# The order of output product, norm and first score in the first pass of an encoder block kernel

## The diff under test

For the first pass the list of jobs is written out anew. The lead tile's two output products and its norm come first, then the other tile's first output product, then the lead's turns, its first query product and first score. The other tile's second output product and its norm follow behind that score, and the rest of the query products after them. The other tile's output products read the scaled weights in the ring, so VectorE no longer multiplies their results by the gate, the two output blocks are free for query weights sooner, and the store of the scaled weights and the first gather of v take new places or waits.

```diff
--- before.py
+++ after.py
@@ -1365,6 +1365,22 @@
                     jobs.append(("score", *order[i - 2]))
             return jobs
 
+        def prepare_first(tiles):
+
+            lead, rest = tiles
+            jobs = [("turn", "mix", lead, half) for half in range(2)]
+            jobs += [("mul", "out", c, lead) for c in range(2)] + [("norm1", lead), ("norm2", lead)]
+            jobs += [("turn", "mix", rest, half) for half in range(2)] + [("mul", "out", 0, rest)]
+            jobs += [("turn", "n2", lead, half) for half in range(2)] + [("mul", "q", 0, lead), ("turnq", 0, lead), ("score", 0, lead)]
+            jobs += [("mul", "out", 1, rest), ("norm1", rest), ("norm2", rest)]
+            jobs += [("mul", "q", 1, lead), ("turnq", 1, lead), ("score", 1, lead)]
+            jobs += [("turn", "n2", rest, half) for half in range(2)]
+            order = [(b, rest) for b in range(2)] + [(b, t) for b in range(2, QW // HALF) for t in tiles]
+            for i in range(0, len(order), 2):
+                both = order[i:i + 2]
+                jobs += [("mul", "q", b, t) for b, t in both] + [("turnq", b, t) for b, t in both] + [("score", b, t) for b, t in both]
+            return jobs
+
         def gate(tiles, gated):
             held = sorted(set(tiles) | set(gated))
             return ([("load", t) for t in held[:SETS]] + [("mul", "gate", c, t) for c in (4, 5) for t in tiles]
@@ -1392,7 +1408,7 @@
         def attend(a_pass):
             return [("open", a_pass)] + [("att", a_pass, it) for it in range(PAIRS * len(ROWS[a_pass]) + ATT_LAG)]
 
-        first = attend(0) + merge(PASSES[0]) + prepare(PASSES[0])
+        first = attend(0) + merge(PASSES[0]) + prepare_first(PASSES[0])
         FIRST2 = first.index(("score", 0, 0)) + 1
         PASS_END = [len(first)]
         JOBS = first
@@ -1404,6 +1420,10 @@
         UNITS_BEFORE = [sum(ALL_UNITS[:p]) for p in range(len(PASSES))]
         OPEN_AT = [JOBS.index(("open", p)) for p in range(len(PASSES))]
         CLOSE_AT = [JOBS.index(("att", p, ALL_UNITS[p] + ATT_LAG - 1)) for p in range(len(PASSES))]
+
+        def from_scaled(n):
+
+            return JOBS[n][:2] == ("mul", "out") and JOBS[n][3] == PASSES[0][1]
 
         PSUM_KINDS = ("turn", "mul", "turnq", "score")
         number, evac_at, evac_of, bank_of = {}, {}, [], {}
@@ -1456,11 +1476,12 @@
                         tok_last[tok_of[n]] = n
             if kind == "mul":
                 what, c, t = job[1:]
-                if (what, c) not in blocks[-2 if what == "out" else -1:] or JOBS[n - 1][0] == "att":
-                    blocks.append((what, c))
-                    block_last.append(None)
-                block_of[n] = max(b for b in range(len(blocks)) if blocks[b] == (what, c))
-                block_last[block_of[n]] = n
+                if not from_scaled(n):
+                    if (what, c) not in blocks[-2 if what in ("out", "q") else -1:] or JOBS[n - 1][0] == "att":
+                        blocks.append((what, c))
+                        block_last.append(None)
+                    block_of[n] = max(b for b in range(len(blocks)) if blocks[b] == (what, c))
+                    block_last[block_of[n]] = n
                 set_of[n] = (value_set if what == "na" else tile_set)[t]
                 set_last[set_of[n]] = n
                 if what in ("ssd", "na"):
@@ -1644,8 +1665,8 @@
             if kind == "load":
                 load_n1(sp, n)
             if kind == "mul":
-                blk = block_of[n]
-                if n == block_last[blk] and blk + RW < len(blocks):
+                blk = block_of.get(n)
+                if blk is not None and n == block_last[blk] and blk + RW < len(blocks):
                     first = min(k for k in block_of if block_of[k] == blk + RW)
                     if not passes_between(n, first):
                         load_block(sp, blk + RW)
@@ -1657,7 +1678,7 @@
                 t = JOBS[n][2]
                 sp.wait_ge(p_mm, number[n] + 1)
                 sp.dma_start(mix[:, t % MIX, :], a["x"][0, t * P:(t + 1) * P, :]).then_inc(s_xin[t % MIX], 16)
-            if n == JOBS.index(("norm1", PASSES[0][-1])):
+            if n == JOBS.index(("mul", "out", 0, PASSES[0][1])):
                 for c in range(2):
                     sp.wait_ge(out_scaled, c + 1)
                     sp.dma_start(w_scr[c], scaled_out[:, c, :, :]).then_inc(s_scaled, 16)
@@ -1716,9 +1737,13 @@
                 last.then_inc(p_mm, 1)
             elif kind == "mul":
                 what, c, t = JOBS[n][1:]
-                blk, f = block_of[n], set_of[n]
+                blk, f = block_of.get(n), set_of[n]
+                weights = scaled_out[:, c, :, :] if from_scaled(n) else w[:, blk % RW, :, :]
                 if part == 0:
-                    pe.wait_ge(s_w[blk % RW], 16 * (blk // RW + 1))
+                    if from_scaled(n):
+                        pe.wait_ge(out_scaled, c + 1)
+                    else:
+                        pe.wait_ge(s_w[blk % RW], 16 * (blk // RW + 1))
                     if what == "gate":
                         pe.wait_ge(s_in[f % SETS], 16 * set_loads(f))
                     elif what == "na":
@@ -1726,7 +1751,7 @@
                     else:
                         pe.wait_ge(p_act, set_ready[f])
                 for k in range(2 * part, 2 * part + 2):
-                    last = nc.tensor.matmul(bank, inT[:, f % SETS, k, :], w[:, blk % RW, k, :], start=(k == 0), stop=(k == KD - 1))
+                    last = nc.tensor.matmul(bank, inT[:, f % SETS, k, :], weights[:, k, :], start=(k == 0), stop=(k == KD - 1))
                 if part == 3:
                     last.then_inc(p_mm, 1)
             elif kind == "turnq":
@@ -2158,7 +2183,7 @@
                 v.wait_ge(p_mm, number[n] + 1)
                 if what != "na":
                     v.wait_ge(p_dve, evac_at[n][1] - 1)
-                if what == "out" and t not in PASSES[0]:
+                if what == "out" and (t not in PASSES[0] or from_scaled(n)):
                     v.wait_ge(s_xin[t % MIX], 16 * (t // MIX + 1))
                     nc.vector.tensor_tensor(part, part, bank, ALU.add).then_inc(p_dve, 1)
                 elif what == "out":
@@ -2380,6 +2405,7 @@
                             nv = m * GRAIN + k
                             if nv == 0:
                                 pool.wait_ge(s_scaled, 32)
+                                pool.wait_ge(p_mm, number[JOBS.index(("mul", "out", 1, PASSES[0][1]))] + 1)
                             if k == 0:
                                 pool.wait_ge(idxT_done, m + 1)
                             if nv >= RV:
```

## The program it belongs to

```python
mixed = jax.nn.sigmoid(gate_ssd) * y_ssd + jax.nn.sigmoid(gate_na) * y_na
h = h + g1[:, None, :] * (mixed @ w_out)              # "out" products
n2 = modulate(h, norm2_g, sh2, sc2)                   # "norm1", "norm2"
h = h + g2[:, None, :] * peer(n2, peer_wq, peer_keys, peer_u, peer_v)
...
def chunk(xc):                                        # 128 tokens
    q = (xc @ w_q).reshape(PEER_CHUNK, PEER_HEADS, 2, PEER_DHALF)      # "q" products
    s = jnp.einsum('thzd,znd->thzn', q, sub_keys).astype(jnp.float32)  # "turnq", "score"
    s1, i1 = lax.top_k(s[:, :, 0], PEER_TOPK)                          # routing
    s2, i2 = lax.top_k(s[:, :, 1], PEER_TOPK)
    ...
    act = jax.nn.gelu(jnp.einsum('thkd,td->thk', u[eidx], xc).astype(jnp.float32), approximate=False)
    return jnp.einsum('thk,thkd->td', (gate * act).astype(v.dtype), v[eidx])
```

## Baseline

| what | value |
|---|---|
| median of three runs | 4039.12 us (4034.76 to 4042.93) |
| profiled execution, its own time | 4038.24 us |
| profiled execution, span | 4036.5 us |
| PE, DVE, ACT, POOL busy | 69%, 60%, 21%, 52% of the span |
| DMA moved | 1422.97 MB, mean 353 GB/s |
| mean granted TensorE clock | 0.829 of full speed |

### Its profile

One profiled execution on the slowest core, in us unless ns is written; L12 is line 12 of the kernel. 1 busy time (PEld: TensorE's weight loads), 2 busy tenths in 40 slices (PEclk: granted clock), 3 DMA queues, 4 the chain that ended last, 5 costly groups with the idle time before them and its releaser, 6 DMA issues.

```text
span 4036.5 us, 41483 instructions
## 1 busy us (share of the span) xinstructions
PE 2780.8 (69%) x14155; PEld 1430.2 (35%) x14155; DVE 2439.2 (60%) x5188; ACT 860.2 (21%) x2059; POOL 2114.5 (52%) x2149
## 2 busy tenths in 40 slices
PE   6899999898966767796676767555757753333334
PEld 4787777544342323332433223122323320000000
DVE  4552446526677756556766665677766667666652
ACT  4333213401143401112333011132320110000000
POOL 1000205013576655556766555676665667777775
PEclk9999999999987878898888878777878986656556
DMA  8944874557999999999999999999999999999998
GB/s 223 257 153 144 230 209 163 182 187 292 400 407 393 401 413 412 413 412 394 395 399 405 411 398 413 402 408 393 395 406 412 387 409 409 410 409 408 401 409 340
DMA packets 472128, 1422.97 MB, mean 353 GB/s; under 512 B 66120, under 2 KB 136752, under 8 KB 463984
## 3 DMA queue, kind: packets, MB, share of 16 engines
q0 software_dynamic: 298768, 1086.75, 69.3%
q1 hardware_dynamic: 173152, 333.58, 23.2%
HBM read 1359.46 MB, written 90.06 MB: 359 GB/s over the span
## 4 chain that ended last, share of the span: by engine, by line
DMA 39%; POOL 12%; issue 9%; DVE 8%; PE 8%; ACT 0%; SPq 0%; DVEq 0%; POOLq 0%; ACTq 0%
DMA ring<-in_peer_u,idx 34%; POOL ring L2395 6%; POOL ring L2388 6%; DMA ring<-in_peer_v,idxT 4%; PE ps_l L1729 4%; DVE ring L2573 4%; PE acc L2619 2%; PE ps_l L1807 1%; DMA lane<-state_scr 0%; PE ps_l L1785 0%; PE ps_l L1802 0%; PE ps_l L1924 0%; PE ps_l L1791 0%; DVE e_f L2496 0%; DVE where L2456 0%
## 5 line engine op out<-in xcount | busy, mean ns | idle before, releaser
L2573 DVE CUSTOM_DVE_ANT_0 ring<-ring,ps_n2F 128x1024 f32<-128x1024 f32 x1024 | 1241.7, 1219 | 936.8 <-DMA ring<-in_peer_u,idx 925.9
L2395 POOL DMA_INDIRECT ring<-in_peer_u,idx x1024 | 998.0, 975 | 827.2 <-DVE dots L2573 580.0
L2619 PE MATMUL acc<-ring,spread 128*32 128x512 f32 x4096 | 720.0, 838 | 965.1 <-DMA ring<-in_peer_v,idxT 965.1
L2388 POOL DMA_INDIRECT ring<-in_peer_v,idxT x1024 | 988.1, 965 | 328.3 <-issue 297.8
L1729 PE MATMUL ps_l<-lane 128*128 128x512 f32 x1856 | 837.5, 605 | 21.1 <-DMA lane<-n_scr 9.9
L2619 PEld LDWEIGHTS acc<-ring,spread 128*32 128x32 f32 x4096 | 146.7, 136 | 1422.9 <-issue 1421.4
L1729 PEld LDWEIGHTS ps_l<-lane 128*128 128x128 f32 x1856 | 350.3, 194 | 476.7 <-issue 467.7
L562 POOL DMA_DIRECT2D bias<-rpb_scr x16 | 13.2, 829 | 323.0 <-PE ps_dt L846 277.8
L1924 PE MATMUL ps_l<-lane 128*128 128x512 f32 x192 | 120.0, 711 | 56.8 <-DVE nmax L2102 56.8
L2425 ACT ACTIVATE dots<-dots 128x32 f32<-128x32 f32 x32 | 7.3, 229 | 628.1 <-DVE dots L2573 627.9
L2012 ACT ACTIVATE st<-st,nmax 128x512 f32<-128x512 f32 x128 | 92.2, 720 | 148.1 <-DVE nmax L2102 146.9
(11 more groups left out here) (361 smaller groups left out, 3958.9 us busy)
## 6 DMA issues: line engine op xcount, KB each, us to landing
lane<-kept_scr SPq DMA_DIRECT2D x46, 2048.0 KB, 10.5
w_z<-in_w_in SPq DMA_DIRECT2D x16, 1024.0 KB, 6.1
adaB<-in_w_ada SPq DMA_DIRECT2D x16, 1024.0 KB
ring<-in_peer_u,idx POOLq DMA_INDIRECT x1024
ring<-in_peer_v,idxT POOLq DMA_INDIRECT x1024, 13.8
kept_scr<-in_w_in SPq DMA_DIRECT2D x6, 2048.0 KB
lane<-w_scr SPq DMA_DIRECT2D x6, 2048.0 KB, 10.4
ada<-in_w_ada SPq DMA_DIRECT2D x8, 1024.0 KB, 18.5
```

Source lines behind the costliest of these rows:

```text
L2388: pool.indirect_dma_start(v_rows[:, nv % RV, :], None, a["peer_v"][0], bass.IndirectOffsetOnAxis(ap=idxT[:, m % 2, col:col + 1], axis=0)). ...
L2395: pool.indirect_dma_start(u_rows[:, n % RU, :], None, a["peer_u"][0], bass.IndirectOffsetOnAxis(ap=idx[:, i % RI, j:j + 1], axis=0)).then_ ...
L2573: nc.vector.tensor_tensor_reduce(out=u_rows[:, n % RU, :], in0=u_rows[:, n % RU, :], in1=ps_n[:, :], scale=1.0, scalar=0.0, op0=ALU.mult, ...
L2619: last = nc.tensor.matmul(acc[q * QUAD:(q + 1) * QUAD, cols], spread[:, m % 2, c0:c0 + QUAD], v_rows[:, nv % RV, cols], start=(g == 0 and ...
```

## Measured

Change in run time: +0.26%.

The kernel after takes 4046.94 us (median of 18 runs) against 4035.67 us before on the same chips: a ratio of 1.0026, 95% interval 1.0019 to 1.0034, or 10.5 us more (7.7 to 13.7). The single runs of the kernel before lie between 4028 and 4043 us. The profiled execution has a span of 4045.1 us against 4036.5.

A forecast was written before the change was run, and what follows sets the result against it. TensorE's path through the gates, then the states' load, was taken to bound the kernel: 20 us late minus 6.4 hidden is 13.6, minus a little for better loads, so 4039 + 13 = 4052 us, range 4036 to 4063.

The forecast's parts named there:

- the one named: Ahead of the second pass's gates: the other tile's norm, behind routing and first gathered rows, holds ScalarE and so TensorE.
- The early gathers: First routing about 898, first gather about 917, some 26 us earlier; no gain, since TensorE's gates precede the first expert sum.
- two stops: TensorE, both products done by about 912, stands until about 928, then again for the norm until 934.
- What of it was hidden: At slot 36 TensorE waited 6.4 us for VectorE's weights; that much of its delay is hidden, the rest is not.
- minus a little for better loads: A small unsized deduction from the 13.6 us loss, giving 4039 + 13 = 4052 us.
- The first term: The second pass's gates start some 20 us later, the last product ending near 984 instead of 964.6.
- the second and third together: Deductions from the 20 us delay: 6.4 us hidden at slot 36, and a little for better loads.
- the sign and the path: Slower, chance 0.75, through late gates: from 1025.6 the chain is gate products, then the states' load at 1111.7.
- The way to the other side: Norm passed without holding TensorE: gates on time, 6.4 us wait saved, about 4031 us; chance of faster 0.13.

## Review

### Why the prediction was right

**The cause was the one named.** The kernel takes 10.5 us more because the new order makes TensorE late ahead of the second pass's gates. VectorE has the other tile's second output sum and norm in its program behind the 18 us of routing and the first gathered rows. ScalarE stands before that norm's root for 27.2 us, and the emptying of the lead's second query product is next in its program, so TensorE stands 14.9 us. With that sum and norm moved between the routing steps and nothing else changed in the program, TensorE's wait was 0.78 us and the kernel took 4030.5 us, 6.9 us less than before. With the old order and the rest of the change kept it took 4033.7 us, 4.4 us less than before. With TensorE alone made 21 us late in the kernel before, gathers not moved, it took 4043.9 us, 6.5 us more.

**The early gathers brought next to nothing.** The forecast said that they gain nothing, since TensorE's gates stand before the first expert sum. The first gathered row was used 20 us earlier (26 were forecast, as the first routing began at 904.3 and not 898), and VectorE then waited 18.0 us at slot 20 for a transpose behind the late products. That wait was not foreseen; it is the same lateness of TensorE, seen one engine further. The kernel before with TensorE made 21 us late has no early gathers, and it came to the work on the states as the kernel after did: its gates started 3.3 us sooner than those of the kernel after, and that work 3.0 us sooner (both counted from the first output product).

**How late TensorE came.** The forecast was two stops, to about 928 and again to 934, a last product ending at 984 and gates about 20 us later. Measured was one stop of 14.9 us to 933.3, the last product ending at 991.5, and gates 22.7 us later (22.3 us counted from the first output product). The second stop did not happen: the norm was ready by the time the score was done. That the total still came out near 20 us is in part luck, since two misses ran against each other. From the end of the last stop to the end of the last product went 58 us and not 50, so this product ended 27 us later than before and not 19. The load of the next pass's normalized input, for which the gates wait, then took 9.3 us from first issue to use (991.9 to 1001.2) where it took 13.4 before (965.0 to 978.5), so that 4 us came back, which the forecast did not have.

After the long stop the products ran at a lower clock at first: the granted clock was 0.50 of full speed, the level of 1.2 GHz, from 933.3 to 940, and 0.70, a mean of that level and of 2.4 GHz, from 940 to 947, and the first two products took 16.2 us instead of 14.0. The windows of the kernel after, from left to right the stretch and its length, the busy time of TensorE, its weight loads, VectorE, ScalarE and GpSimd, then the granted clock, the DMA share and GB/s:

```profile
918.40:933.30 14.90, 0.03 (x1) 0.00 (x0) 9.26 (x15) 0.69 (x2) 8.24 (x8) 0.68 0.56 185
933.30:940.00 6.70, 5.11 (x21) 4.39 (x22) 6.60 (x13) 2.39 (x4) 3.83 (x3) 0.50 0.96 353
940.00:947.00 7.00, 7.00 (x12) 2.94 (x12) 6.69 (x22) 0.00 (x0) 2.84 (x3) 0.70 0.91 315
```

**What of it was hidden.** The forecast was 6.4 us, TensorE's wait for VectorE's weights at slot 36, "minus a little for better loads". This is the step whose size was off. The stretch from the start of the gates to the first expert sum shortened by 9.5 us, from 86.6 to 77.1. In the kernel before the 6.4 us wait left a slower clock behind it, 0.62 of full speed granted from 1025.3 to 1033 us, a mean of the two levels. The kernel after has 1.00 from 1041.3 to 1049 us. The Trainium skill, TensorE: Matmul & The Clock Gate, Part 1: The HAM clock gate, says that the clock has a low level of 1.2 GHz after idling and a high one of 2.4 GHz when busy. By that, the wait costs its own length and a slow stretch after it, and the trace agrees: the rows at 1025.53 and 1041.57 below have the same 68 matmuls in 32.24 us before and 29.45 us after.

The timeline of the kernel before, and then of the kernel after:

```profile
1025.26 0.34 PE L2585 MATMUL ps_turn<-ident,weight 128*32 128x32 f32 x8 [6.35 <-DVE weight L2522]
1025.53 32.24 PE L1729 MATMUL ps_l<-lane 128*128 128x512 f32 x68
```

```profile
1041.57 29.45 PE L1754 MATMUL ps_l<-lane 128*128 128x512 f32 x68
```

The windows behind the weights' transpose, before and then after, have the granted clock third from the right:

```profile
1025.30:1033.00 7.70, 7.70 (x19) 3.45 (x20) 7.53 (x19) 1.47 (x5) 4.45 (x5) 0.62 0.94 342
```

```profile
1041.30:1049.00 7.70, 7.70 (x27) 3.52 (x27) 6.40 (x16) 4.51 (x11) 5.86 (x7) 1.00 1.02 393
```

So 9.5 us of TensorE's lateness were free, and not 6.4. The kernel before with TensorE made 7 us late by one repeated query product bears this out: its first expert sum came 2.3 us earlier than before, counted from the first output product, and its time was unchanged (ratio 0.9998, 0.9989 to 1.0007).

**What came back later.** Another 4.6 us came back between the first expert sum and the work on the states (66.6 us before, 62.0 after). The states' load is the end of that stretch. From its first issue to the work on it went 20.4 us before (1111.23 to 1131.62) and 15.7 us after (1124.54 to 1140.27). The windows from that issue to that use, before and then after, have the DMA share second from the right and GB/s last. The share is 1.03 in the one and 0.98 in the other, and the DMA engines moved 8.3 MB before the states were used in the kernel before and 5.9 MB after (GB/s times the length):

```profile
1111.23:1131.62 20.39, 3.36 (x24) 1.06 (x25) 10.71 (x24) 4.49 (x13) 15.82 (x16) 0.63 1.03 405
```

```profile
1124.54:1140.27 15.73, 1.41 (x21) 0.47 (x13) 7.24 (x16) 4.49 (x13) 12.07 (x13) 0.63 0.98 372
```

GpSimd issued its gathers at the same pace in both (16 in 20.4 us, 13 in 15.7), so the likely difference is what was still in the queues when the load was issued: a gather of v took 15.7 us from issue to landing before and 10.2 after (median, 1090 to 1145 us). In the kernel after GpSimd had been held by TensorE for 20.7 us from 940 to 1140, against 9.6 before. All of the other runs fall on the same two sides. With the norm between the routing steps and with TensorE 21 us late the load took 15.2 and 16.6 us, at shares of 1.01 and 0.99. With the old order and with TensorE 7 us late it took 20.1 and 20.4 us, at 1.03. The load was short where TensorE's gates started 50 us or more after the first gathered row was used (50, 54 and 74 us), and long where it was 30 to 37 us: the gathers then had run far enough ahead of TensorE to be held. The Trainium skill, Trainium Kernel Development and Optimization, Key Constraints, says that transfers issued from the SyncE and GpSimd queues share the same 16 DMA engines and interleave; the trace agrees, since a load issued by SyncE lands sooner when fewer of GpSimd's gathers stand in the queues. That the gathers are the reason was read from the traces before, after and of four experiments, and not tested alone.

**The sum.** Forecast: 20 late, 6.4 hidden, a little back, 13 us more, 4052 us. Traces: 22.3 late, 9.5 hidden, 4.6 back, 8.2 us more; the profiled executions differ by 8.6 us and the timed runs by 10.5 (7.7 to 13.7). The first term was 2.3 us too small and the second and third together 7 us too small, so that misses offset each other here too; the sign and the path held. The sum had no term for what the rest of the change brings by itself, 4.4 us less with the old order (0.8 to 8.1); the measured 10.5 holds it too, as far as the two add up. And 4052 us was counted from 4039 us for the kernel before, which took 4035.7 us in the 18 runs.

**The way to the other side.** The forecast had it that the kernel takes about 4031 us if the norm is passed without holding TensorE, as the gates then start on time and the 6.4 us wait is saved. With the norm between the routing steps it took 4030.5 us, but not in that way, and the match of the number is partly luck. The gates started 8.9 us later than before, 9.0 us came back up to the first expert sum (the wait and the slow clock behind it), and 5.1 us at the load of the states. Of the 6.9 us, 4.4 are there with the old order too. So whether the earlier gathers are worth anything once TensorE is not held is not shown.

### What to carry to other kernels

When a job is moved to start one engine earlier, write down for every engine what now stands in front of what in its own program: a small step of another tile (here the root of a norm, 0.2 us) in front of the emptying of a bank can stop TensorE for as long as the step's own producer is busy. An early start of a stream was worth next to nothing here, since another engine, which must act once in every stretch of that stream, was made later. Price a wait on TensorE's path with the slow clock behind it, and a delay by what it frees for the loads that follow.

### What was not expected of the hardware

A TensorE wait of 6.4 us was worth 9.5 us, with the slower clock behind it (32.24 against 29.45 us for the same 68 matmuls). The states' load took 15 to 17 us from issue to use where the DMA engines had a share of 0.98 to 1.01 in that stretch, and 20 us at 1.03. TensorE made 21 us late, with nothing else changed, gave back 3.7 us there by itself (66.6 to 62.9 us from the first expert sum to the work on the states), and TensorE made 7 us late gave back nothing (66.6).
